# Between a feed-forward stage and the next block's projections: block 0 turned alone, in other banks, with ACT's scaling and DVE's last addition moved ahead

### Which function is being tuned?

```python
def first_block(x, ...):
    ...
    h = rmsnorm(x, g_ff_pre[l])
    y = jnp.square(jax.nn.relu(h @ w_ff1[l])) @ w_ff2[l]
    x = x + rmsnorm(y, g_ff_post[l])
    return x

def second_block(x, c, ...):
    ...
    h = rms_norm(x, norm1_w[l]) * (1.0 + scale1) + shift1
    proj = h @ w_in[l]
    aq, ak, av, gq, gk, gv, gg, glr = jnp.split(proj, split_points, axis=-1)
    att = sliding_window_attention(...)
    ...
    x = x + gate1 * mixed
    h2 = rms_norm(x, norm2_w[l]) * (1.0 + scale2) + shift2
    x = x + gate2 * peer_ffn(h2, ...)      # gathers 128 rows of u and of v for each token
    return rms_norm(x, final_norm_w)
```

### Which lines change?

Block 0 is transposed into banks 2 and 3 and block 1 into banks 4 and 5; before, it was banks 4 and 5 for block 0 and 2 and 3 for block 1. PE starts on block 0 when block 0 is normalised, and no longer waits for block 1. ACT scales block 0 right behind the post-norm root of block 3, ahead of the squares of block 2 and the normalising of block 1. DVE scales and adds block 3 to X first, and only then splits block 0 and takes the reciprocal of block 2.

```diff
         def turn_bank(b, i):
-            return bank[(4, 2, 4, 6)[b] + i]
+            return bank[(2, 4, 2, 6)[b] + i]
...
@@ ACT, evac_post
                             act.activation(t, t, ACT.Sqrt, scale=1.0 / D, bias=epsc[:]).then_inc(post_ready, 1)
+                            if s == 2 and b == NB - 1:
+                                turned(N_ATT2, 0, scol[:, 0, :], mod[:, 0:8])
                             if following is not None:
                                 if b >= 1:
                                     squares(following, b - 1)
                                 if b >= 2:
                                     normed(following, b - 2)
                 if following == N_ATT2:
-                    turned(N_ATT2, 0, scol[:, 0, :], mod[:, 0:8])
+                    turned(N_ATT2, 1, scol[:, 0, :], mod[:, 0:8])
                     normed(following, NB - 2)
-                    turned(N_ATT2, 1, scol[:, 0, :], mod[:, 0:8])
                     squares(following, NB - 1)
                     turned(N_ATT2, 2, scol[:, 0, :], mod[:, 0:8])
...
@@ PE
             def turned(b):
-                pe.wait_ge(xn_ready, BLOCKS[N_ATT2] + max(2, b + 1))
+                pe.wait_ge(xn_ready, BLOCKS[N_ATT2] + b + 1)
                 if b == 2:
                     pe.wait_ge(ht_ready, KT * N_ATT2 + 2)
...
@@ DVE, add_post
                 for b in range(NB):
                     if s == 2:
                         add_rounds(1, b)
-                    if s == 2 and b == NB - 1:
-                        reciprocal_root(following, b - 1)
-                        split_turned(0)
                     dve.wait_ge(post_ready, NB * s + b + 1)
...
                     if b > 0 and not (s == 2 and b == NB - 1):
                         reciprocal_root(following, b - 1)
                 if s == 2:
+                    split_turned(0)
+                    reciprocal_root(following, NB - 2)
                     split_turned(1)
                 reciprocal_root(following, NB - 1)
```

### What did one profiled run look like?

How to read it: one execution, slowest core, us unless ns; L and a number is a source line. 1 busy time by engine, 2 the same in 40 slices (tenths; PEclk the granted TensorE clock), 3 DMA queues, 4 the chain that set the end, 5 groups by cost and what they waited for, 6 DMA issues and landing times.

```text
span 2600.6 us, 27346 instructions
## 1 busy us (share of the span) xinstructions
PE 2203.3 (85%) x9500; PEld 1387.6 (53%) x9500; DVE 1484.0 (57%) x3388; ACT 655.1 (25%) x1534; POOL 1184.3 (46%) x1128
## 2 busy tenths in 40 slices
PE   7999999989999989889887777777777777777766
PEld 6877798878988977666652222222222222222222
DVE  2424313357466343567997776477764677644544
ACT  3225432341011134542311222122222122221211
POOL 5200114120000112222557777767777677777565
PEclk9999999999999999889999999999999999999999
DMA  3211132134544222105889999999999999999988
GB/s 145 72 61 66 50 114 105 42 123 176 195 191 150 81 93 83 52 33 205 313 323 410 409 409 410 409 409 410 409 409 410 409 386 409 410 410 409 379 331 324
DMA packets 170791, 665.45 MB, mean 256 GB/s; under 512 B 19616, under 2 KB 20144, under 8 KB 160176
## 3 DMA queue, kind: packets, MB, share of 16 engines
q0 software_dynamic: 147456, 536.94, 52.4%
q1 hardware_dynamic: 23216, 127.00, 13.2%
HBM read 661.76 MB, written 2.10 MB: 255 GB/s over the span
## 4 chain that ended last, share of the span: by engine, by line
PE 42%; POOL 24%; DVE 11%; DMA 11%; issue 10%; ACT 2%; SPq 0%; ACTq 0%; POOLq 0%; DVEq 0%
POOL area L540 13%; POOL weights L531 11%; PE bank L1008 10%; PE bank L1009 9%; PE bank L1010 9%; DMA weights<-in_peer_u,scratch 6%; DMA area<-in_peer_v,scratch 5%; DVE weights L1853 4%; PE bank L1050 2%; PE bank L1106 2%; PE bank L1180 1%; PE bank L1161 1%; PE bank L1380 1%; PE bank L1438 1%; PE bank L1067 1%
## 5 line engine op out<-in xcount | busy, mean ns | idle before, releaser
L1380 PE MATMUL bank<-area,gain_row 128*128 128x512 f32 x1872 | 918.2, 614 | 305.3 <-DMA area<-in_peer_v,scratch 262.8
L1853 DVE CUSTOM_DVE_ANT_0 weights<-weights,bank 128x1024 f32<-128x1024 f32 x504 | 605.2, 1219 | 381.0 <-DMA weights<-in_peer_u,scratch 379.0
L1380 PEld LDWEIGHTS bank<-area,gain_row 128*128 128x128 f32 x1872 | 319.5, 190 | 897.6 <-ACT gain_row L904 509.8
L531 POOL DMA_INDIRECT weights<-in_peer_u,scratch x504 | 480.1, 953 | 213.8 <-issue 144.9
L540 POOL DMA_INDIRECT area<-in_peer_v,scratch x512 | 489.8, 957 | 183.0 <-issue 143.4
L459 POOL CAST weights_split<-weights 128x2048 fp32r<-128x2048 f32 x25 | 47.8, 1910 | 852.4 <-DMA weights<-in_w_in 516.1
L904 ACT ACTIVATE gain_row<-ident,scratch 128x128 f32<-128x128 f32 x468 | 186.6, 401 | 955.4 <-PE bank L1380 955.4
L1008 PE MATMUL bank<-h_T_high,weights_split 128*128 128x512 f32 (+1 forms) x528 | 207.9, 394 | 0.6 <-POOL weights_split L460 0.6
L1010 PE MATMUL bank<-h_T_high,weights_split 128*128 128x512 f32 (+1 forms) x528 | 206.3, 391 | 0.0
L1009 PE MATMUL bank<-h_T_low,weights_split 128*128 128x512 f32 (+1 forms) x528 | 206.3, 391 | 0.0
L1494 DVE CAST weights_split<-weights 128x2048 fp32r<-128x2048 f32 x41 | 50.4, 1230 | 207.3 <-DMA weights<-in_w_ff 121.2
(11 more groups left out here) (294 smaller groups left out, 2988.2 us busy)
## 6 DMA issues: line engine op xcount, KB each, us to landing
weights<-in_w_ff SPq DMA_DIRECT2D x32, 1024.0 KB, 4.8
scratch<-in_w_ada SPq DMA_DIRECT2D x48, 512.0 KB, 6.4
weights<-in_w_in SPq DMA_DIRECT2D x22, 1024.0 KB, 4.8
area<-in_w_pq SPq DMA_DIRECT2D x4, 2048.0 KB, 10.1
area<-in_peer_v,scratch POOLq DMA_INDIRECT x512, 14.3
weights<-in_peer_u,scratch POOLq DMA_INDIRECT x504, 14.2
weights<-in_w_mk SPq DMA_DIRECT2D x4, 1024.0 KB, 4.8
weights<-in_w_out SPq DMA_DIRECT2D x4, 1024.0 KB, 4.7
```

Source lines behind the costliest of these rows:

```text
L531: pool.indirect_dma_start(up_slot(b, r), None, A["peer_u"], index).then_inc(u_landed[k], 16)
L1380: ins = pe.matmul(bank[half][:], wdiag[:, (done + i) % 4, :], vring[r % RING][:, half * COLS:(half + 1) * COLS], start=(first and i == 0), ...
L1853: dve.tensor_tensor_reduce(out=up_slot(b, r), in0=up_slot(b, r), in1=token[b][:], scale=1.0, scalar=0.0, op0=ALU.mult, op1=ALU.add, accum_ ...
```

### How fast was the old version?

| what | value |
|---|---|
| median of 3 runs | 2610.92 us |
| the profiled execution | 2602.49 us, span 2600.6 us, granted clock 0.98 |
| busy share of the span | PE 85%, DVE 57%, POOL 46%, ACT 25% |
| PE, 923 to 931 us: granted clock | 0.79 |
| DVE, L1535 (scale by row), twelve times | 1283 ns least, 1285 ns median, 3318 ns most |
| DVE, L1537 (add to X), twelve times | 1224 ns median, 1226 ns most |
| ACT, L566 normalising block 1 | 1.13 us |
| ACT, L576 and L560 (squares and root of block 2) | 915.23 to 916.69 us |

### What happened to the run time?

Change in run time: +0.28%.

| | kernel before | changed kernel |
|---|---|---|
| median of 42 runs each | 2601.33 us | 2609.84 us |
| lowest and highest | 2598.03 and 2614.92 us | 2603.63 and 2620.28 us |
| profiled execution, its span | 2602.49, 2600.6 us | 2606.61, 2604.8 us |
| ratio, with its 95% interval | | 1.0028 (1.0019 to 1.0038) |

The changed kernel is slower by 0.28%, about 7 us by this ratio; the two medians stand 8.5 us apart. The interval lies clear of 1, and 0.28% is just inside the 0.3% that the forecast took as its middle band, though the interval reaches beyond it. The two profiled executions differ by 4.1 us. The three runs of the kernel before that stood ahead of the prediction had a median of 2610.92 us; over 42 runs it is 2601.33 us.

The account below looks back on a forecast made before the run. The prediction took the chain of waits through block 0 to the first product as the bound; a hold of 1.7 to 2.8 us and up to 1 us of clock made about +2 us on 2610.92: 2612.5 us, range 2604 to 2618.

Parts of the forecast that it names:

- middle band: Whole kernel: time within 0.3% either way, chance 0.89; faster by over 0.3% 0.05, slower by over 0.3% 0.06.
- the early turn of block 0: First product: if DVE's scaling and addition of block 3 keep 1.28 and 1.22 us, PE starts at 921.9, gaining 1.4 us.
- DVE would be held: Block 3's scaling or addition held by POOL's long subtraction; first product near 925.0 to 926.1 us, 1.7 to 2.8 us later.
- blocks 1 to 3 keep slack: Behind block 0's products: blocks 1 to 3 keep slack behind the products; no size given.
- The clock: PE's idle time ahead of the first product becomes longer, so the lower clock may cost up to another 1 us.
- the rest of the kernel only shifts along: Behind the turned blocks: the rest of the kernel shifts along; no size given.
- The sum: Whole kernel: about +2 us on 2610.92 us, under a tenth of a per cent, inside the runs' own spread.
- The level: Whole kernel's forecast time: 2612.5 us, range 2604 to 2618, from a start of 2610.92 us.

Follow-up runs that it names:

- the second comparison: Changed kernel run again, nothing edited, with the kernel before also run again; changed: 2610.09 us, ratio to the kernel before 1.0019 (1.0001 to 1.0036).

### Why the prediction had the right direction and named the cause, but too small a loss

The cause of the slowdown is that DVE's scaling and addition of block 3, put ahead of the splits of block 0, now run while POOL splits a chunk of weights, and the two engines hold each other up. The pair took 2.18 + 5.43 us instead of 1.28 + 1.22, and the first product of the next stage began 13.36 us behind the last feed-forward product instead of 10.96. With POOL's split moved behind the addition, and all else of the change kept, the pair took 2.51 us, the first product came at 9.55 us, and the ratio to the kernel before went from 1.0028 to 0.9987 (0.9972 to 1.0002). With DVE's new order alone in the kernel before, the first product came at 13.40 us. The Trainium skill describes this (SBUF — State Buffer, "Who interferes with whom"): a VectorE instruction with two SBUF inputs and a GpSimd instruction that reads SBUF share one read interface, and whichever comes first keeps it for its whole length. This trace agrees: the addition ended 1.09 us behind POOL's subtraction, about its own length.

Point by point:

- That the early turn of block 0 would gain 1.4 us at the first product if DVE's pair kept its usual 1.28 and 1.22 us: right. With the hold removed the first product came 1.4 us earlier than before. The gain is real and is lost again in DVE's queue.
- That DVE would be held: right, and seen from one earlier row of the kernel before, where the scaling took 3.32 us beside POOL. The forecast took one of the two instructions to be held; both were, the first by POOL's cast (2.18 us) and the second by its subtraction (5.43 us). The cast, which stands right ahead of the subtraction (914.49 to 916.38 us in the kernel before), was left out. The start of the first product was forecast 1.7 to 2.8 us later than before, and measured 2.4 us later, so this miss cost the forecast little.
- That blocks 1 to 3 keep slack, so that PE never waits for them behind its first product: right. From the products of block 0 on, PE has no idle time up to the turning of block 3 in either kernel.
- The clock: forecast up to 1 us more. With PE kept busy by transposes that nobody uses, the products of block 0 took 5.86 us, against 8.49 in the changed kernel and 7.34 in the one before: 1.1 us more is lost to the low clock in one pair of profiles, and in a second pair only 7.49 - 7.35 = 0.1 us. The term was sized about right for these 48 products.
- That the rest of the kernel only shifts along: borne out in one pair of profiles and not in the other. From the first gate row of the second block to the end, the changed kernel took 1482.6 and 1485.4 us, the kernel before 1483.0 and 1482.8. In the profile that took 1485.4, the granted clock was 0.91 in two stretches of 20 us where the kernel before has 1.00.
- The sum: this step failed. The terms, 1.7 to 2.8 us and up to 1 us, were closed to +2 us, near their lower end, and the time given with it, 2612.5 us, is only 1.6 us above its start. In the two pairs of profiles the stages show 3.6 and 2.6 us, which the terms would have held. The measured ratio of 1.0028 is 7.3 us (4.9 to 9.9), and that of the second comparison, 1.0019, is 4.9 us. So by the ratios the loss was about two and a half to three and a half times what the sum said, and more than its terms could give.
- The level: the forecast of 2612.5 us stood on a median of three runs, 2610.92 us. Over 42 runs the kernel before has 2601.33 us. The changed kernel's 2609.84 us lies inside the range of 2604 to 2618 us, but it came so near by luck: a start that was 9.6 us too high and a loss that was 6.9 us too small (1.6 us forecast, 8.5 between the medians) leave only 2.7 us between forecast and measurement. The forecast of no more than 0.3% either way, at 0.89, came out at 0.28%, just inside, with an interval that reaches to 0.38%.

What stays open is the rest of the shift, 7.3 us less the 2.6 to 3.6 us that the stages show. The traces kept can't hold all of it: the profiled executions themselves differ by only 4.1 and 4.0 us. A stage behind where the changed kernel loses more each time was not found. The attention stage of the second block took 135.1 and 135.2 us in two profiles of the kernel before, and 135.1 and 134.3 us in two of the changed kernel; what came after it was 2.6 us longer in one of the changed kernel's profiles and no longer in the other. The kernel before, compared with itself, gave 1.0011 (0.9995 to 1.0028), so effects of one or two per mille between two loads of the same program can't be ruled out as a part of it. That is only argued. The second comparison's interval, 1.0001 to 1.0036, holds both 3 us and 7 us.

### What carries over to other kernels?

Before an instruction of VectorE with two SBUF inputs is moved ahead in its queue, look at what GpSimd does at the new time, and not only at the data that it waits for: here 2.5 us of work became 7.6 us, and all that stood behind it in the queue came late. If both have to run, let the one that nobody waits for yet go second; one wait of GpSimd, moved by one chunk, turned a loss of 2.4 us at the first product into a gain of 1.4 us. Where a difference of 0.1 to 0.3% arises is seen in the stages of a trace sooner than in a dozen timed runs, but a trace is of one execution, and the same 48 products of the changed kernel took 8.49 us in one and 7.49 in another. And a start level read from three runs can be off by more than the change is worth.

### What did the runs show of the hardware that was not expected?

POOL's cast, with one input and one output in SBUF, holds DVE as well: the scaling that began 1.1 us before the cast's end took 2.18 us. The hold works both ways in one chain: POOL's subtraction, started while the held scaling still ran, took 5.37 us instead of 4.52. DVE's instructions that read one operand from a bank weren't held here: beside POOL's cast at 924.04 us the subtraction from a bank kept its usual length, as this row of the changed kernel's timeline shows.

```profile
924.61 0.69 DVE L1523 TENSOR_TENSOR h_T_low<-bank,h_T_high 128x512 fp32r<-128x512 f32 x1
```

A longer time at the low clock can also fall on a busy PE, far from any standstill that the change touches. In the profile of DVE's new order alone, the stretches of 250 to 300 us read

```profile
250.00:276.00 26.00, 25.65 (x115) 16.92 (x114) 12.43 (x63) 14.31 (x44) 0.00 (x0) 0.80 0.02 5
276.00:300.00 24.00, 21.79 (x95) 18.38 (x95) 10.18 (x41) 13.66 (x37) 0.00 (x0) 0.65 0.00 1
```

against this in the kernel before:

```profile
250.00:276.00 26.00, 25.57 (x143) 17.11 (x141) 15.01 (x75) 16.11 (x49) 0.00 (x0) 1.00 0.01 3
276.00:300.00 24.00, 20.90 (x112) 18.81 (x111) 8.49 (x31) 12.87 (x36) 1.66 (x1) 0.93 0.12 45
```

PE was busy for 25.65 of the 26 us and had no more idle time than in the kernel before, yet the granted clock was 0.80 and then 0.65, and the last feed-forward product came 9.7 us later (922.08 against 912.33 us). In stretches of 4 us the clock reads 1.00 from 232 to 264 us, 0.68 in the next and 0.50 from 268 to 288 us; ahead of the fall PE was busy for 3.90 to 4.00 us of each. Such an event is over half of the whole spread of the runs, 2598 to 2615 us for the kernel before. The twelve runs of this kernel fit it: four, the profiled one among them, took 2615.7 to 2616.2 us at a mean granted clock of 0.974 to 0.975, and six took 2605.4 to 2606.7 us at 0.979 to 0.980. What sets it off no run here shows.
